# Token rows scattered once to a table of expert slots, plain loads per expert, and an FP32 router

### What is the reference?

```python
def moe_swiglu(x, w_router, w_gate, w_up, w_down):
    xt = x.reshape(-1, d)
    logits = jnp.dot(xt, w_router).astype(jnp.float32)
    top_logit, top_e = lax.top_k(logits, TOP_K)          # 2 of 8
    gate = jax.nn.softmax(top_logit, axis=-1)
...
    x_rows = xt[row_tok].reshape(n_blocks, MOE_BLOCK, d)
    def expert_block(args):
        xb, e = args
        return swiglu(xb, w_gate[e], w_up[e], w_down[e])
...
    out = jax.ops.segment_sum(y_rows, row_tok, num_segments=n_tok)

def reference(x, ...):
    mix = even_mixer(x, e_w_in, e_b_forget, e_sinks, e_w_out)
    x = layer_norm(ALPHA * x + mix, e_ln1_g, e_ln1_b)
    x = layer_norm(ALPHA * x + swiglu(x, e_w_gate, e_w_up, e_w_down), e_ln2_g, e_ln2_b)
    mix = odd_mixer(x, o_w_in, ..., o_w_out, lambda_init)
    x = layer_norm(ALPHA * x + mix, o_ln1_g, o_ln1_b)
    ffn = moe_swiglu(x, o_w_router, o_w_gate, o_w_up, o_w_down)
    return layer_norm(ALPHA * x + ffn, o_ln2_g, o_ln2_b)
```

### What does the change do?

- The router's logits are one FP32 matmul per block of 128 columns, from `xt_plain`, which ScalarE alone copies out of PSUM. The split of the router's weights and `xtl` for this transposition are gone.
- GpSimd zeroes `x_slots`, a DRAM table of 8 x 128 rows, by 16 stores of 128 x 512 floats out of `hth`, early in layer 0. After the router VectorE works out for each token the two rows it goes to, and GpSimd scatters the rows of x by four indirect stores. Each later expert's rows are one plain load from the table.
- `find_rows`, the one-hot matrix and the copy into `slot_tok` stay only in the second pass (more than 128 tokens for an expert) and, of the one-hot matrix, in the last expert.
- The units right after two of the norms start on the first half of the contraction, and wait for the last transposed tile ahead of the second half.
- In the last expert the order of the output halves of the last two `down` units is changed, and the first half's scatter stands ahead of the last two products of the second half.

```diff
...
         y_rows = nc.dram_tensor("y_rows", (N_EXP * P, D), F32, kind="Internal").ap()
+        x_slots = nc.dram_tensor("x_slots", (N_EXP * P, D), F32, kind="Internal").ap()
+        x_to = sb("x_to", [P, 2 * TB], I32)
         x_rows = nc.dram_tensor("x_rows", (TOK, D), F32, kind="Internal").ap()
...
         bias = work[:, 0:B_END]
-        wr_raw = extra[:, 5712:5776].rearrange("p (k n) -> p k n", n=8)
+        xt_plain = [spare[:, 2048 - D * tb:3072 - D * tb].rearrange("p (k n) -> p k n", k=KT) for tb in range(TB)]
         sub_g = work[:, B_END:B_END + 128]
...
             pool.dma_start(bias, bias_cst).then_inc(tables_in, 16)
-            pool.dma_start(wr_raw, w_router).then_inc(tables_in, 16)
-
+            pool.dma_start(wr[:, :, :], w_router).then_inc(tables_in, 16)
+
+            pool.memset(hth[:, :].bitcast(F32), 0.0).then_inc(zeros_rdy, 1)
+            pool.wait_ge(zeros_rdy, 1)
             pool.wait_ge(cum_rdy, 1)
...
             pool.dma_start(cum_all, cum_rows.partition_broadcast(P)).then_inc(cum_in, 16)
+            for e in range(N_EXP):
+                for c in (slice(0, 512), slice(512, D)):
+                    pool.dma_start(x_slots[e * P:(e + 1) * P, c], hth[:, :].bitcast(F32)).then_inc(slots_zero, 16)
             for n, (s, v) in enumerate(((o_ev, 4), (src_rdy, 2), (o_ps, 6))):
...
 
-                pool.wait_ge(ix_rdy, n)
+                pool.wait_ge(ix_rdy, n - (N_EXP - 1))
                 pool.wait_ge(ga_ps, n)
...
             pool.memset(y, 0.0).then_inc(ye_rdy, 1)
-            pool.wait_ge(xr_out, 32)
+            pool.wait_ge(slots_zero, 2 * N_EXP * 16)
+            pool.wait_ge(src_rdy, 8)
+            pool.wait_ge(x_to_rdy, 1)
+            for i in range(2 * TB):
+                pool.indirect_dma_start(out=x_slots[:, :],
+                                        out_offset=bass.IndirectOffsetOnAxis(ap=x_to[:, i:i + 1], axis=0),
+                                        in_=x[:, i // 2, :], in_offset=None,
+                                        bounds_check=N_EXP * P - 1, oob_is_err=False).then_inc(x_put, 16)
+            pool.wait_ge(x_put, 16 * 2 * TB)
             for n in range(1, N_EXP):
-                gather_rows(n)
+                pool.wait_ge(ga_ps, n)
+                pool.dma_start(xg, x_slots[n * P:(n + 1) * P, :]).then_inc(ga_in, 16)
             pool.wait_ge(pick_rdy, 1)
...
             with pool.If(more > 0):
+                pool.wait_ge(xr_out, 32)
                 for n in range(N_EXP, 2 * N_EXP + 1):
...
 
-            def to_rows(k, bank):
+            def to_rows(k, bank, t=None):
 
...
                     for kt in range(KT):
+                        if t and (b, kt) == (0, 4):
+                            turned(t, 3)
                         c = slice(b * P, b * P + P)
...
 
-            def to_rows_wide(k, bank):
+            def to_rows_wide(k, bank, t=None):
 
...
                     for kt in range(KT):
+                        if t and (b, kt) == (0, 4):
+                            turned(t, 3)
                         c = slice(b * P, b * P + P)
...
                         pe.wait_ge(lo_rdy, k + 1)
-                    r = to_cols(k, 4 + i % 2, width) if width else to_rows(k, 4 + i % 2)
+                    r = to_cols(k, 4 + i % 2, width) if width else to_rows(k, 4 + i % 2, 3 if k == K_IN_O else None)
                     r.then_inc(w_used, 1)
...
             even_end()
-            turn(2)
+            turn(2, wait=False)
+            turned(2, 2)
             for i, (what, c) in enumerate(FFN_ORDER):
...
                         pe.wait_ge(f_gate if what == "gate" else f_up, c)
-                    r = to_rows_wide(k, 0 if what == "gate" else 2)
+                    r = to_rows_wide(k, 0 if what == "gate" else 2, 2 if i == 0 else None)
                     r.then_inc(w_used, 1)
-            turn(3)
+            turn(3, wait=False)
+            turned(3, 2)
             project(K_IN_O, 8 * [None] + 4 * [256])
...
 
-            def logits(tb, t):
+            def logits(tb):
 
                 for kt in range(KT):
-                    r = mm(ps[4 + tb][:, 0:16], t[:, kt, tb * P:(tb + 1) * P], wrt[:, kt, :],
-                           start=t is xth and kt == 0, stop=t is xtl and kt == KT - 1)
-                return r
+                    if kt % 4 == 0:
+                        pe.wait_ge(xth_rdy, 4 * 5 + 2 * tb + kt // 4 + 1)
+                    r = mm(ps[4 + tb][:, 0:N_EXP], xt_plain[tb][:, kt, :], wr[:, kt, :],
+                           start=kt == 0, stop=kt == KT - 1)
+                r.then_inc(lg_ps, 1)
 
...
 
-            pe.wait_ge(wr_l, 1)
+            pe.wait_ge(tables_in, 2 * 16)
             keep_warm(WARM_ROUTE[0], 3)
             turn_router(0)
-            pe.wait_ge(xth_rdy, 4 * 5 + 2)
-            logits(0, xth)
+            logits(0)
             keep_warm(WARM_ROUTE[1], 3)
             turn_router(1)
-            pe.wait_ge(xtl_rdy, 4 * 5 + 2)
-            logits(0, xtl).then_inc(lg_ps, 1)
-            pe.wait_ge(xth_rdy, 4 * 5 + 4)
-            logits(1, xth)
-            pe.wait_ge(xtl_rdy, 4 * 5 + 4)
-            logits(1, xtl).then_inc(lg_ps, 1)
+            logits(1)
 
...
 
-                pe.wait_ge(oh_rdy, n + 1)
+                pe.wait_ge(oh_rdy, n - (N_EXP - 3))
                 for tb in range(TB):
...
                             pe.wait_ge(ye_rdy, e * 2 + 1)
-                        ends = last and j == PER_EXP - 1
-                        for i in range(4):
-                            r2, n = (i % 2, i // 2) if ends else (i // 2, i % 2)
-                            r = down(c, half, j, r2, n)
-                            if ends and i == 1:
-                                r.then_inc(y_half, 1)
+                        if last and j == PER_EXP - 2:
+                            for r2 in range(2):
+                                r = down(c, 0, j, r2, 0)
+                        elif last and j == PER_EXP - 1:
+                            for r2 in range(2):
+                                r = down(c, 1, j, r2, 0)
+                            r.then_inc(y_half, 1)
+                            for r2 in range(2):
+                                r = down(c, 0, j - 1, r2, 1)
+                            scatter_last(N_EXP, 0)
+                            for r2 in range(2):
+                                r = down(c, 1, j, r2, 1)
+                        else:
+                            for i in range(4):
+                                r = down(c, half, j, i // 2, i % 2)
                     else:
...
                             pe.wait_ge(sc_acc, e * 4 - (4 * N_EXP - 3))
+                        else:
+                            pe.wait_ge(oh_rdy, 2)
                         for tb in range(TB):
...
                         r.then_inc(oht_ps, 1)
-                    if j == 8 and not last:
-                        if again:
-                            pe.wait_ge(oht_rdy, e - (N_EXP - 2))
+                    if j == 8 and again:
+                        pe.wait_ge(oht_rdy, e - (N_EXP - 2))
                         find_rows(e + 1)
...
                     act.wait_ge(xt_ps, 4 * t + i + 1)
-                    A(xth[:, 4 * half:4 * half + 4, tb * P:(tb + 1) * P],
+                    A(xt_plain[tb][:, 4 * half:4 * half + 4, :] if t == 5 else
+                      xth[:, 4 * half:4 * half + 4, tb * P:(tb + 1) * P],
                       ps[bank][:, :].rearrange("p (k n) -> p k n", k=4), ACT.Copy).then_inc(xth_rdy, 1)
...
                         act.wait_ge(f_h, n + 1)
+                        if n == 0:
+                            act.wait_ge(slots_zero, 2 * N_EXP * 16)
                         A(hidden(n)[0], gate_sum, ACT.Copy).then_inc(f_hi, 1)
...
                 norm_end(n, 1, roots, gb_extra)
-                turned(t)
                 if k < N_DENSE - 1:
+                    turned(t)
                     split(k - 1 + SPLIT_AHEAD)
...
 
-            lg, eq, cand, oh1, lg2, oh2, g1o, g2o, chosen, pos = (rt[i] for i in (0, 1, 2, 3, 4, 5, 6, 7, 10, 11))
+            eq, cand, oh1, lg2, oh2, g1o, g2o, chosen, pos = (rt[i] for i in (1, 2, 3, 4, 5, 6, 7, 10, 11))
             rev_b = revidx.unsqueeze(1).to_broadcast([P, TB, 8])
...
             def pick_top(tb, src, m, c, k1):
-                link(dve.tensor_reduce(m[:, tb:tb + 1], src[:, tb, :], AX_X, ALU.max))
-                link(dve.scalar_tensor_tensor(out=c[:, tb, :], in0=src[:, tb, :], scalar=m[:, tb:tb + 1], in1=revidx,
+                link(dve.tensor_reduce(m[:, tb:tb + 1], src, AX_X, ALU.max))
+                link(dve.scalar_tensor_tensor(out=c[:, tb, :], in0=src, scalar=m[:, tb:tb + 1], in1=revidx,
                                               op0=ALU.is_equal, op1=ALU.mult))
...
                 dve.wait_ge(lg_ps, tb + 1)
-                link(dve.tensor_reduce(lg[:, tb, :], ps[4 + tb][:, 0:16].rearrange("p (i n) -> p n i", i=2), AX_X, ALU.add))
+                lg = ps[4 + tb][:, 0:N_EXP]
```

(47 more changed lines are left out.)

### What did one profiled run look like?

One profiled execution on the slowest core, in us unless ns is written; L12 is line 12 of the kernel. 1 busy time (PEld: TensorE's weight loads), 2 busy tenths in 40 slices (PEclk: granted clock), 3 DMA queues, 4 the chain that ended last, 5 costly groups with the idle time before them and its releaser, 6 DMA issues.

```text
span 1430.5 us, 19346 instructions
## 1 busy us (share of the span) xinstructions
PE 1401.8 (98%) x7238; PEld 1189.3 (83%) x7238; DVE 1130.5 (79%) x1024; ACT 956.4 (67%) x881; POOL 36.7 (3%) x29
## 2 busy tenths in 40 slices
PE   9999999999999999999999999999999999999996
PEld 8998888889988888888888888888888888888885
DVE  4637655575567888888888898888888888889997
ACT  4655544444644777777777777777777777778774
POOL 1000000000000000000000000000000000000200
PEclk9999999999999999999999999999999999999999
DMA  9515555544146999999999999999999999999960
GB/s 365 222 63 206 202 181 190 193 148 177 60 168 257 416 420 383 367 392 369 355 410 386 367 366 398 367 365 397 367 351 413 377 369 378 392 385 359 388 265 31
DMA packets 62787, 438.55 MB, mean 307 GB/s; under 512 B 7096, under 2 KB 7120, under 8 KB 11152
## 3 DMA queue, kind: packets, MB, share of 16 engines
q1 hardware_dynamic: 59904, 425.75, 77.1%
q0 software_dynamic: 2688, 11.85, 2.3%
q10 hardware_dynamic: 144, 0.27, 0.1%
HBM read 431.54 MB, written 6.30 MB: 306 GB/s over the span
## 4 chain that ended last, share of the span: by engine, by line
PE 92%; DVE 5%; ACT 2%; issue 1%; DMA 0%; SPq 0%; DVEq 0%; ACTq 0%
PE ps L509 26%; PE ps L511 26%; PE ps L510 26%; PE ps L564 6%; PE ps L565 3%; PE ps L889 2%; DVE wlo L1263 1%; PE ps L625 1%; PE ps L677 1%; PE ps L516 1%; ACT whi L973 1%; PE ps L652 1%; PE ps L538 0%; DMA x<-x_in 0%; PE ps L847 0%
## 5 line engine op out<-in xcount | busy, mean ns | idle before, releaser
L1263 DVE TENSOR_TENSOR wlo<-raw,whi 128x2048 fp32r<-128x2048 f32 x398 | 909.8, 2291 | 192.2 <-ACT whi L973 190.4
L973 ACT ACTIVATE whi<-raw 128x2048 fp32r<-128x2048 f32 x398 | 762.1, 1918 | 231.9 <-PE ps L511 228.4
L509 PE MATMUL ps<-whi,xt 128*128 128x512 f32 (+1 forms) x1144 | 441.1, 386 | 2.4 <-ACT xt L988 1.6
L511 PE MATMUL ps<-whi,xt 128*128 128x512 f32 (+1 forms) x1144 | 434.3, 380 | 0.0
L510 PE MATMUL ps<-wlo,xt 128*128 128x512 f32 (+1 forms) x1144 | 433.7, 379 | 0.0
L509 PEld LDWEIGHTS ps<-whi,xt 128*128 128x128 f32 x1144 | 215.4, 188 | 46.2 <-DVE wlo L1263 4.8
L511 PEld LDWEIGHTS ps<-whi,xt 128*128 128x128 f32 x1144 | 215.1, 188 | 41.3
L510 PEld LDWEIGHTS ps<-wlo,xt 128*128 128x128 f32 x1144 | 215.5, 188 | 38.4
L509 PE MATMUL ps<-whi,hth 128*128 128x512 f32 x464 | 182.6, 393 | 0.5 <-DVE wlo L1263 0.5
L511 PE MATMUL ps<-whi,htl 128*128 128x512 f32 x464 | 181.0, 390 | 0.0
L510 PE MATMUL ps<-wlo,hth 128*128 128x512 f32 x464 | 180.7, 389 | 0.0
(11 more groups left out here) (240 smaller groups left out, 866.6 us busy)
## 6 DMA issues: line engine op xcount, KB each, us to landing
raw<-w_moe SPq DMA_DIRECT2D x336, 1024.0 KB, 7.1
raw<-w_dense SPq DMA_DIRECT2D x62, 1024.0 KB, 4.8
raw<-vec_rows POOLq DMA_DIRECT2D x4, 1024.0 KB, 6.7
y_rows<-work SPq DMA_DIRECT2D x8, 512.0 KB, 8.6
x<-x_in SPq DMA_DIRECT2D x2, 512.0 KB, 5.3
raw<-w_dense SPq DMA_DIRECT2D x2, 512.0 KB, 10.1
raw<-cum_rows POOLq DMA_DIRECT2D x1, 1024.0 KB, 7.5
x_rows<-x SPq DMA_DIRECT2D x2, 512.0 KB, 3.0
```

The lines of the kernel that those rows point to most:

```text
L509: mm(o, lh, rh, start=start, stop=False)
L511: return mm(o, ll, rh, start=False, stop=stop)
L973: A(unit(whi, j), raw[:, slot * UNIT:(slot + 1) * UNIT], ACT.Copy).then_inc(hi_rdy, 1)
L1263: dve.tensor_tensor(unit(wlo, j), raw[:, slot * UNIT:(slot + 1) * UNIT], unit(whi, j).bitcast(F32), ALU.subtract).then_inc(lo_rdy, 1)
```

### What were the times without the change?

| what | value |
|---|---|
| median of 3 runs | 1431.2 us (1430.47 to 1432.07) |
| the profiled execution | 1432.34 us, span 1430.5 us |
| granted TensorE clock, mean of the span | 0.992 |
| busy: PE, DVE, ACT, POOL | 1401.8, 1130.5, 956.4, 36.7 us |
| chain that ended last, by engine | PE 92%, DVE 5%, ACT 2%, issue 1% |
| window 1178.5 to 1297.9 us (experts): PE busy, DMA share | 119.40 of 119.40 us, 0.97 at 381 GB/s |
| window 1297.9 to 1417.0 us (last expert): PE busy, DVE busy | 118.23, 108.18 of 119.10 us |
| window 438 to 462 us (router): PE busy, granted clock | 22.20 of 24.00 us, 0.86 |
| tail: the four L1608 additions on DVE | from 1418.07 to 1420.83 us, 0.74 or 0.75 us each |
| vec_rows loads issued by GpSimd (L469) | 107.96, 128.79 and 413.83 us |

### Did it help?

The kernel needs nearly the same time, 0.43% less.

The changed kernel takes 1425.48 us (median of 7 runs, 1424.16 to 1428.03) against 1431.2 us before (median of 7, 1428.87 to 1432.25). The ratio is 0.9957, with a 95% interval of 0.9948 to 0.9966: 0.43% faster. The profiled execution has a span of 1424.6 us, against 1430.5.

The account below looks back on a forecast made before the run. The prediction took TensorE to bound the kernel where the change acts most often. Its terms, 3.2 + 2.4 + 1.2 - 0.8 = 6.0 us saved from 1431.2 us, gave 1425.2 us, range 1422.4 to 1428.8 us.

Parts of the forecast that it names:

- find_rows: Two one-column products per expert leave TensorE's queue: 0.46 us saved in each of seven experts, 3.2 us together.
- the indirect gathers: GpSimd's gathers of expert rows, issued some 85 us before they were needed: losing them was to save nothing.
- The start after the norms: After two norms the first product waits for one VectorE remainder of 0.63 us fewer: 1.2 us saved together.
- The router: Plain logits let VectorE's choice for block 0 start earlier, so TensorE's warming products end sooner: 2.4 us saved.
- the new slot arithmetic on VectorE: Ten small operations for the slot numbers after the router, about 2 us in VectorE's idle time: no loss.
- The tail: Four scatter products (0.9 us) ahead of the last down product, two 0.67 us additions off the chain: roughly 0.4 us lost.
- The last expert: A one-hot pair (0.5 us) is added on VectorE, called the tighter engine there: 0.4 us lost.
- The other side: Zeroing stores delay the first norm's load or crowd weight loads: 10 us wait, about 1435 us; slower by over 0.2%: 0.04.

### Why was the prediction right in its time and wrong in several terms?

The forecast was 1425.2 us and the kernel took 1425.48. The main cause is the one forecast: the products that found each expert's token rows are gone from TensorE's queue. TensorE is busy all through an expert, and the distance from one expert to the next fell from 119.30 to 118.77 us; over seven experts 3.7 us of the 5.9 us between the two spans. With only the two one-column products put back into the changed kernel in each of seven experts, the distance was 119.27 us and the kernel took 1429.11 us. With the slot table alone on the kernel before, it took 1428.86 us against 1432.22 us beside it.

**find_rows, forecast 3.2 us, measured 3.7.** The prediction took the two products out of a queue that is never empty, seven times. The mechanism was right. Its price of 0.46 us, read off the start of the second product after them, was slightly too low: with them an expert is 0.53 us longer, of which the products alone make 0.50. That the indirect gathers cost nothing was right too (for expert 1 the gather was issued at 495.4 us and its rows were transposed at 574.5, 79 us later and not 85): with plain loads kept and only the products put back, 0.03 us per expert is left for the gathers and VectorE's work together.

**The start after the norms, forecast 1.2 us, measured 2.7.** The prediction let the first product after two norms wait for one of VectorE's remainders fewer. The waits did shrink by 0.6 us each. The step that failed was to stop there. TensorE was idle for 1.78 us ahead of the first product after the second norm, and the granted clock then fell: products of 256 columns went from 0.12 to 0.21 us apart, and the window from 322 to 350 us had a clock of 0.94. With 1.19 us of idle time it stayed at 1.00, and from that first product to the third norm's warming products it took 114.81 instead of 116.31 us, 1.5 us less. The full wait put back into the changed kernel brought the 0.94 and the 116.3 us back (1428.99 us), and the earlier start alone on the kernel before took it away (1429.07 us against 1432.42 beside it). All five profiled kernels with the earlier start had 1.00 in this window and all three without it 0.94. Why the clock falls after the longer wait stays open. The Trainium skill, "TensorE: Matmul & The Clock Gate", section "What's actually happening", says that the clock gate's default is the throttled state, which activity releases, and names the levels 1.2 and 2.4 GHz; the spacing of 0.21 against 0.12 us agrees.

**The router, forecast 2.4 us, measured 1.0.** The prediction took VectorE's remainders out of the chain and had the second block's sums wait, as before, for the eight warming products, 2.4 us sooner. The sums did come earlier, by 2.1 us, but behind something else: the second block's plain products (16 passes, 1.97 us, behind ScalarE's copy) and then VectorE's choice from them, for which TensorE idles 0.38 us. The larger miss is the assumption that everything after the sums keeps its length. In both kernels a stretch at half clock follows the router's waits. The granted clock before, from 451 to 457 us, and after, from 449 to 455 us:

```profile
451.00:453.00 2.00, 2.00 (x10) 2.00 (x11) 1.68 (x12) 1.47 (x3) 0.00 (x0) 0.50 0.97 406
453.00:455.00 2.00, 2.00 (x14) 1.93 (x14) 0.90 (x4) 0.18 (x1) 0.00 (x0) 0.50 1.02 430
455.00:457.00 2.00, 2.00 (x11) 2.00 (x10) 2.00 (x3) 0.00 (x0) 0.00 (x0) 0.50 1.00 422
```

```profile
449.00:451.00 2.00, 2.00 (x13) 1.93 (x14) 1.33 (x8) 1.28 (x2) 0.00 (x0) 0.50 1.01 422
451.00:453.00 2.00, 2.00 (x11) 2.00 (x11) 1.86 (x7) 0.10 (x1) 0.04 (x1) 0.50 1.01 426
453.00:455.00 2.00, 2.00 (x13) 2.00 (x12) 1.67 (x4) 0.66 (x2) 2.00 (x1) 0.61 1.03 434
```

After the change it lies less on the warming products and more on the first gather, whose 32 products take 5.25 us instead of 4.45; the first two sums of the second block take 0.60 instead of 0.23 us. Those 0.8 and 0.4 us are what is missing from the 2.1. With the old router in the changed kernel the gather took 4.40 us, and from the first warming products to expert 0 it was 22.23 us against 21.31, so the router is worth 0.9 us. By time alone this stays open within the interval (1426.28 us); the traces carry it.

That the new slot arithmetic on VectorE costs nothing was right: its last remainder of the first gather starts at 456.86 us, ahead of the end of the warming products at 458.19.

**The tail, forecast 0.4 us lost, measured 1.7.** The prediction put four scatter products (0.9 us) ahead of the last `down` product and took two additions of 0.67 us off the chain. By its own numbers that is 0.4 us gained, not lost (2 x 0.67 less 0.9), so already the sign of this term was wrong. In the trace the scatter products take about 1.2 us and the additions give back 0.6. What was missed altogether: with the halves' order changed, the last weight unit is needed after half of the unit ahead of it, and its low part comes 0.69 us too late, a new wait that the first product after it makes longer still (0.51 us). With the old order of outputs and the old place of the scatter in the changed kernel, the stretch from the last hidden transposition to the end was 22.32 us instead of 24.07, and the whole took 1424.61 us. By the traces that is the faster kernel; by time alone the two (ratios 0.9943 and 0.9957) are not told apart.

**The last expert, forecast 0.4 us lost, measured 0.15 gained.** The prediction put a one-hot pair on VectorE and called that the tighter engine of this stretch. That reading was wrong: in the window 1297.9 to 1417.0 us TensorE was busy for 118.23 of 119.10 us and VectorE for 108.18. The pair delayed nothing. The kernel before has a wait for ScalarE and then VectorE's remainders in its chain near 1313 to 1327 us, which is absent after the change. It goes with the slot table: the two profiled kernels without the table take 120.41 and 120.42 us for this stretch and have the wait, the six with it take 120.25 to 120.31 and don't. Which part of the table removes it was not tested.

**The other side, zeroing in the way of the first gain and bias load, forecast about 1435 us.** It didn't happen. The sixteen stores were issued from 46.6 to 54.6 us and landed in at most 16.2 us, and the load they might have delayed was issued at 107.84 us. They didn't crowd the weight loads enough to matter either: with the table alone on the kernel before, the first norm's last write of x began at 127.14 us, against 127.08, with the same granted clock of 0.83 from 64 to 74 us in both.

So the total was met by luck, since misses of opposite sign cancelled: the norms and find_rows gave 2.0 us more than forecast, the last expert 0.55, the router 1.4 and the tail 1.3 less.

### What carries over to other kernels?

Where one engine is busy without a gap, price each instruction removed from its queue by the distance from one repetition to the next, not by its duration, and check that distance with the removed pair put back alone. Where TensorE waits between stages, half a microsecond of idle time can be worth more than itself: look at the granted clock behind each such wait, in more than one execution. Before the order of outputs in a tail is changed, ask when the weights of the later unit are ready.

### What did the runs show of the hardware?

A wait of 1.78 us was followed by the lower clock in each of three profiled kernels, and one of 1.19 us at the same place of the program in none of five. It isn't the length of the wait alone: the wait ahead of the first product after the first norm is as long (1.78 us in the same three kernels), and there the clock stayed at 1.00 from 127 to 150 us in every trace. Nor does a place always behave the same: near 413 to 417 us all eight wait 1.62 us ahead of a product of 512 columns, and the clock then fell only in the changed kernel with the old tail (0.50 from 413 to 416 us, 1.00 in the changed kernel). That cost this kernel's profiled execution the 1.5 us again: from the second norm's first product to the third norm's warming products it took 116.46 us, where the other four with the earlier start took 114.81 to 114.86. So the earlier start removed one such place and doesn't guard the rest, and what decides was not found.

Early in the kernel the clock varies between executions too. The window from 64 to 74 us had a granted clock of 0.83 in the kernel before and 1.00 in the changed one. A stretch at half clock near the start fell at 11 to 13 us in the kernel before, on warming products, and at 15 to 17 us in the changed one, on the first weight unit, and by 38 us the changed kernel was 1.3 us behind. By the first norm the two were within 0.1 us.

Two one-column products with 128 x 128 FP32 weights cost 0.50 us in a queue of 512-column products that follow each other every 0.23 us, a little more than two of those (0.46 us).
